# Differential attention: the order of maxima, combinations, exponentials and score products

## What was changed

Four things are altered. VectorE: the combination of unit u+1 stands between the first and the second maximum of unit u+2. ScalarE: after the copy of T(u) come the second exponential of unit u+1 and then the first of unit u+2; exponentials and copy no longer wait for their own end. TensorE: S(u+2, 0) stands before O(u), S(u+2, 1) after it. The slots of this stage are fixed: S(., 0) in slot 0, S(., 1) in slot 1, T in slot 2, O in slot 3; jobs elsewhere go on in turn, each from the slot after its predecessor's.

```diff
-    def job(self, *name):
+    def job(self, *name, slot=None):
         assert name not in self.jobs, name
-        self.jobs[name] = len(self.jobs)
+        n = self.next if slot is None else slot
+        self.jobs[name] = n, self.uses[n]
+        self.uses[n] += 1
+        self.next = (n + 1) % SLOTS
         return name
...
     for u in range(E_UNITS):
-        plan.job("T", "even", u)
+        plan.job("T", "even", u, slot=2)
         if u + 2 < E_UNITS:
-            plan.job("S", "even", u + 2, 0)
-            plan.job("S", "even", u + 2, 1)
-        plan.job("O", "even", u)
+            plan.job("S", "even", u + 2, 0, slot=0)
+        plan.job("O", "even", u, slot=3)
+        if u + 2 < E_UNITS:
+            plan.job("S", "even", u + 2, 1, slot=1)
...
-            exps(0)
-            exps(1)
+            exps(0, 0)
+            exps(0, 1)
+            exps(1, 0)
             for u in range(E_UNITS):
...
-                own(nc.scalar.activation(pt[:, u % 2, 0:n], v[:, 0:n], ACT.Copy), ev("T", "even", u))
+                own.free(nc.scalar.activation(pt[:, u % 2, 0:n], v[:, 0:n], ACT.Copy), ev("T", "even", u))
+                if u + 1 < E_UNITS:
+                    exps(u + 1, 1)
                 if u + 2 < E_UNITS:
-                    exps(u + 2)
+                    exps(u + 2, 0)
...
-            maxima(0)
-            maxima(1)
+            maxima(0, 0)
+            maxima(0, 1)
+            maxima(1, 0)
             combine(0)
-            for u in range(E_UNITS):
-                if u + 1 < E_UNITS:
-                    combine(u + 1)
+            maxima(1, 1)
+            for u in range(E_UNITS - 1):
                 if u + 2 < E_UNITS:
-                    maxima(u + 2)
+                    maxima(u + 2, 0)
+                combine(u + 1)
+                if u + 2 < E_UNITS:
+                    maxima(u + 2, 1)
...
                 if u + 2 < E_UNITS:
-                    scores(u + 2)
+                    scores(u + 2, 0)
                 v = begin("O", "even", u)
                 evacuated(pe, "T", "even", u)
...
                 end(mm, "O", "even", u)
+                if u + 2 < E_UNITS:
+                    scores(u + 2, 1)
```

More of the change, by code:

```diff
@@ L67, in __init__ @@
         self.jobs, self.pieces = {}, []
-    def job(self, *name):
+        self.uses, self.next = [0] * SLOTS, 0
+    def job(self, *name, slot=None):
         assert name not in self.jobs, name
-        self.jobs[name] = len(self.jobs)
+        n = self.next if slot is None else slot
+        self.jobs[name] = n, self.uses[n]
+        self.uses[n] += 1
+        self.next = (n + 1) % SLOTS
         return name
@@ L141, in make_plan @@
     for u in range(2):
-        plan.job("S", "even", u, 0)
-        plan.job("S", "even", u, 1)
+        for i in range(2):
+            plan.job("S", "even", u, i, slot=i)
     for u in range(E_UNITS):
-        plan.job("T", "even", u)
+        plan.job("T", "even", u, slot=2)
         if u + 2 < E_UNITS:
-            plan.job("S", "even", u + 2, 0)
-            plan.job("S", "even", u + 2, 1)
-        plan.job("O", "even", u)
+            plan.job("S", "even", u + 2, 0, slot=0)
+        plan.job("O", "even", u, slot=3)
+        if u + 2 < E_UNITS:
+            plan.job("S", "even", u + 2, 1, slot=1)
     for kt in range(4, 8):
@@ L497, in slot @@
         def slot(job):
-            n = jobs[job] % SLOTS
+            n = jobs[job][0]
             return ps[:, 2 * n:2 * n + 2, :].rearrange("p b n -> p (b n)")
@@ L504, in filled @@
         def filled(eng, *job):
-            n = jobs[job]
-            eng.wait_ge(s_mm[n % SLOTS], n // SLOTS + 1)
+            n, before = jobs[job]
+            eng.wait_ge(s_mm[n], before + 1)
             return slot(job)
         def evacuated(eng, *job):
-            n = jobs[job]
-            eng.wait_ge(s_ev[n % SLOTS], n // SLOTS + 1)
+            n, before = jobs[job]
+            eng.wait_ge(s_ev[n], before + 1)
         def ev(*job):
-            return s_ev[jobs[job] % SLOTS], jobs[job] // SLOTS + 1
+            return s_ev[jobs[job][0]], jobs[job][1] + 1
         def landed(eng, g):
@@ L814, in _, with exps @@
                 own(nc.scalar.activation(xth[:, kt, :], v[:, 0:TOK], ACT.Copy), s_xhi)
[L816 to L827, removed]
-            exps(0)
-            exps(1)
+            def exps(u, i):
+                n = keys(u // 4)
+                if i == 0 and u >= 3:
+                    filled(act, "T", "even", u - 3)
+                if i == 1 and u >= 2:
+                    act.wait_ge(s_comb, u - 1)
+                act.wait_ge(s_nb, 2 * u + i + 1)
+                st = soft[:, u % 4, :]
+                own.free(nc.scalar.activation(p1[:, u % 2, 0:n] if i else p0[:, u % 3, 0:n],
+                                              slot(("S", "even", u, i))[:, 0:n], ACT.Exp, bias=st[:, 2 + i:3 + i],
+                                              scale=E_SCALE, accum_out=st[:, 4 + i:5 + i]), ev("S", "even", u, i))
+            exps(0, 0)
+            exps(0, 1)
+            exps(1, 0)
             for u in range(E_UNITS):
@@ L1203, in _, with maxima @@
                 own(xt_low(("mix", "a", kt), kt, v[:, 0:TOK]), ev("mix", "a", kt))
-            def maxima(u):
+            def maxima(u, i):
                 st = soft[:, u % 4, :]
[L1207 to L1211, removed]
+                v = filled(dve, "S", "even", u, i)
+                own(nc.vector.tensor_reduce(st[:, i:i + 1], v[:, 0:keys(u // 4)], AX, ALU.max))
+                own(nc.vector.tensor_scalar(st[:, 2 + i:3 + i], st[:, i:i + 1], -E_SCALE, None, ALU.mult), s_nb)
             def combine(u):
@@ L1684, in begin @@
                 assert next(order) == job, job
-                n = jobs[job]
-                if n >= SLOTS:
-                    pe.wait_ge(s_ev[n % SLOTS], n // SLOTS)
+                n, before = jobs[job]
+                if before:
+                    pe.wait_ge(s_ev[n], before)
                 return slot(job)
             def end(ins, *job):
-                ins.then_inc(s_mm[jobs[job] % SLOTS], 1)
+                ins.then_inc(s_mm[jobs[job][0]], 1)
             added = []
@@ L1832, in _, with scores @@
                 evacuated(pe, "even", "bv", m)
-            def scores(u):
+            def scores(u, i):
                 m, h = u // 4, u % 4
@@ L1837, in scores @@
                 at_ = slice(P * m, P * m + P)
[L1838 to L1848, removed]
+                f = slice(64 * i, 64 * i + 64)
+                v = begin("S", "even", u, i)
+                for lo in range(0, keys(m), 512):
+                    hi = min(lo + 512, keys(m))
+                    mm = three(v[:, lo:hi], (qt_h[f, h, at_], qt_l[f, h, at_]), (kt_h[f, h, lo:hi], kt_l[f, h, lo:hi]),
+                               True, True)
+                end(mm, "S", "even", u, i)
+            for u in range(2):
+                scores(u, 0)
+                scores(u, 1)
             for u in range(E_UNITS):
```

## The computation

```python
def diff_attn_core(q, k, v, lam):
    s = jnp.einsum('bqhmd,bkhmd->bhmqk', q, k).astype(F32) * (B_HEAD_DIM ** -0.5)
    p = jax.nn.softmax(s, axis=-1)
    a = p[:, :, 0] - lam * p[:, :, 1]
    return jnp.einsum('bhqk,bkhd->bqhd', a.astype(v.dtype), v)
```

## Baseline

| | |
|---|---|
| median of 3 runs | 2132.48 us (2041.8 to 2138.52) |
| profiled execution | 2040.56 us, span 2038.8 us |
| PE (TensorE matmul) busy | 1725.0 us (85%) |
| DVE (VectorE) busy | 945.6 us (46%) |
| ACT (ScalarE) busy | 519.8 us (25%) |
| combinations of the stage (L1223) | 24, first starts at 353.8 us, last at 458.8 us |
| maxima of 768 keys (L1210), 374 to 462 us | x32, 30.6 us busy |
| exponentials (L825), 374 to 462 us | x33, 29.3 us busy, 27.2 us idle before them |
| granted TensorE clock | 0.50 from 352 to 374 us, 0.91 from 374 to 462 us |

### Its profile

The page is one execution under the profiler, slowest core; times in us unless marked ns, Lnnn a source line. Parts: engine busy times, 40 slices in busy tenths (PEclk is TensorE's granted clock), DMA queues, the critical chain, the costliest instruction groups (busy, mean ns, idle before and its releaser), DMA issues.

```text
span 2038.8 us, 22579 instructions
## 1 busy us (share of the span) xinstructions
PE 1725.0 (85%) x8276; PEld 1177.2 (58%) x8276; DVE 945.6 (46%) x1700; ACT 519.8 (25%) x862; POOL 150.0 (7%) x226
## 2 busy tenths in 40 slices
PE   6899997988797789898499699878589988989980
PEld 6688886776676546457478667657544433333330
DVE  4876455664486442435685855564431111111124
ACT  2322223661232223333332243212211110111111
POOL 1000000230001000000101000000000000000002
PEclk9899998798988889799799899879689999999996
DMA  8232351012414200204432300001659999999993
GB/s 327 83 139 110 114 210 39 11 37 83 165 45 158 98 1 21 83 32 163 163 124 105 143 21 1 1 0 50 247 222 423 423 422 423 423 423 423 422 418 130
DMA packets 55795, 353.06 MB, mean 173 GB/s; under 512 B 7408, under 2 KB 7664, under 8 KB 18720
## 3 DMA queue, kind: packets, MB, share of 16 engines
q1 hardware_dynamic: 43056, 306.88, 37.4%
q0 software_dynamic: 12656, 45.07, 6.0%
HBM read 332.26 MB, written 23.59 MB: 175 GB/s over the span
## 4 chain that ended last, share of the span: by engine, by line
PE 28%; DMA 13%; DVE 8%; SPq 2%; issue 1%; ACT 1%; POOL 0%; DVEq 0%; POOLq 0%; ACTq 0%
DMA early<-in_experts 9%; PE ps L2113 5%; PE ps L1730 3%; PE ps L1732 3%; PE ps L1731 3%; DMA raw<-in_experts 3%; PE ps L2134 2%; PE ps L1917 2%; PE ps L2018 2%; SPq L581 2%; PE ps L2094 2%; PE ps L1780 2%; PE ps L2040 1%; PE ps L2027 1%; PE ps L2065 1%
## 5 line engine op out<-in xcount | busy, mean ns | idle before, releaser
L1730 PE MATMUL ps<-whi,xth 128*128 128x512 f32 (+1 forms) x768 | 303.3, 395 | 27.1 <-DVE cq_f L1296 10.3
L1731 PE MATMUL ps<-wlo,xth 128*128 128x512 f32 (+1 forms) x768 | 300.4, 391 | 0.0
L1732 PE MATMUL ps<-whi,xtl 128*128 128x512 f32 (+1 forms) x768 | 300.0, 391 | 0.0
L1630 DVE TENSOR_TENSOR hid<-hid,ps 128x256 f32<-128x256 f32 x33 | 13.9, 421 | 369.9 <-ACT hid L1008 369.9
L1730 PEld LDWEIGHTS ps<-whi,xth 128*128 128x128 f32 x768 | 147.8, 192 | 59.5 <-DVE cq_f L1296 10.7
L1732 PEld LDWEIGHTS ps<-whi,xtl 128*128 128x128 f32 x768 | 147.7, 192 | 30.1
L1731 PEld LDWEIGHTS ps<-wlo,xth 128*128 128x128 f32 x768 | 147.9, 193 | 28.9
L2113 PE MATMUL ps<-early,xe_t 128*64 128x512 f32 x624 | 142.3, 596 | 13.8 <-DMA early<-in_experts 12.7
L1057 DVE TENSOR_TENSOR wlo<-raw,whi 128x2048 fp32r<-128x2048 f32 (+2 forms) x46 | 102.2, 2222 | 68.8 <-ACT whi L754 53.8
L1306 DVE TENSOR_REDUCE stat<-ps 128x1 f32<-128x768 f32 x64 | 61.3, 957 | 138.3 <-PE ps L1928 99.4
L754 ACT ACTIVATE whi<-raw 128x2048 fp32r<-128x2048 f32 (+2 forms) x46 | 85.6, 1860 | 146.2 <-PE ps L1732 53.3
(11 more groups left out here) (395 smaller groups left out, 2833.5 us busy)
## 6 DMA issues: line engine op xcount, KB each, us to landing
early<-in_experts SPq DMA_DIRECT2D x129, 1024.0 KB, 26.1
raw<-in_experts SPq DMA_DIRECT2D x54, 1024.0 KB, 25.9
raw<-in_ada SPq DMA_DIRECT2D x40, 1024.0 KB, 6.8
ring<-in_experts SPq DMA_DIRECT2D x15, 1024.0 KB, 27.7
raw<-in_even SPq DMA_DIRECT2D x14, 1024.0 KB, 4.9
raw<-in_second SPq DMA_DIRECT2D x10, 1024.0 KB, 4.9
pair_dram<-tmp POOLq DMA_DIRECT2D x66, 128.0 KB, 5.7
early<-in_ada SPq DMA_DIRECT2D x8, 1024.0 KB, 18.4
```

The lines of the kernel that those rows point to most:

```text
L1730: nc.tensor.matmul(v, a[0], b[0], start=first, stop=False)
L1731: nc.tensor.matmul(v, a[0], b[1], start=False, stop=False)
L1732: return nc.tensor.matmul(v, a[1], b[0], start=False, stop=last)
```

## On the chip

Change in run time: +0.57%.

The changed kernel took 2150.77 us (median of 7 runs, 2053.23 to 2159.49) against 2132.48 us before. The ratio is 1.0057, 95% interval 1.0037 to 1.0077: about 12 us slower. The time lies above the predicted range, and the direction is the opposite of the 3 us gain forecast.

A forecast was written before the change was run, and what follows sets the result against it. VectorE was expected to wait for TensorE in each large unit: 0.70 + 1.17 + 0.3 + 1.18 + 1.5 + 0.1 = 4.95 us against 5.14, 16 x 0.2 = 3 us saved. Predicted 2129 us, range 2034 to 2141.

The forecast's parts named there:

- predicted range: Whole kernel time: 2034 to 2141 us around 2129 us, taken from the spread of measured times of the same kernel.
- 3 us gain forecast: Differential attention, 16 large units: about 0.2 us of VectorE's 1.31 us idle time kept per unit, 3 us in all.
- The step that failed: Eight small units of the differential attention: no gain or loss put, since their work forms the same chain as large units.
- TensorE's own work: Large units: about 4.6 us each on TensorE, which would allow a gain of 8 us in all.
- The forecast chain: Small units: transposes, one score product, maximum and combination, the same chain as in large units; nothing put for it.
- The small terms: Freed self-waits of ScalarE and fixed PSUM slots in the differential attention: worth under 1 us.
- 4.95 us by a ring: Large unit: 0.70 transposes' weight loads, 1.17 product, 0.3 drain, 1.18 maximum, 1.5 combination, 0.1 back to TensorE; VectorE waits for TensorE.
- the 0.2 forecast: Large units: about 0.2 us gained per unit, out of VectorE's 1.31 us of idle time.
- The strongest case to the other side: Large units: ring through TensorE with copy and exponentials queued on ScalarE, 5.5 us each, costing 6 us, about 2138 us.

## Afterwards

### Why the prediction was wrong

Stage times here run from a GpSimd transfer just ahead of the differential attention to the stage's last post-processing. A small unit has 256 keys, a large one 768. The ring is the chain of work that leads from one combination to the next.

**The main cause.** The change makes TensorE set the pace from one unit to the next, and this stage begins with TensorE at half clock (granted 0.50). The stage took 128.05 us before and 141.24 us after. With only the old order put back, and the fixed slots and freed self-waits of the change kept, the stage took 129.40 us and the kernel 1.0003 times the time of before (0.9992 to 1.0015), where the change took 1.0057 times. So the order alone costs 11.8 us. With idle time of TensorE filled by useless matmuls, so that most small units ran at full clock, the two orders' stages took 123.89 (old) and 123.40 us (new), in one profile of each: the loss was gone. That makes the half clock the condition of the loss. Most of it, 7.5 us, falls in the first four large units, as the clock came back only in the fourth of them, later than in the old order.

**The step that failed.** For the eight small units the prediction put nothing, because the new order gives them the same chain as the large ones: transposes, one score product, maximum, combination. It took TensorE's own work as no limit (about 4.6 us of a large unit). Nothing was costed at the clock of these units, though the granted clock of 0.50 between 352 and 374 us stood in the profile before. At this clock the new order takes 3.64 us a unit and the old one 3.11 us. In the old order VectorE's idle time ends with the exponential, and the ring holds no TensorE work. In the new order TensorE has no idle time: transposes 0.61, first score product 0.94, product with the values 1.15 and second score product 0.94 us make the 3.64 us. At full clock the new order takes 2.73 us, with one of the useless matmuls in it, against 3.09 us. The sign of the change turns with the clock.

**What the step left out on TensorE.** The forecast chain alone would take about 3.4 us of a small unit at half clock (an estimate: from the start of the transposes, 367.50 us, to the end of the next combination, 370.81 us, and 0.06 us of hand-over); the queue of TensorE's own work makes it 3.64 us. That queue is longer than in the old order, for the same jobs: there the two score products stand together and overlap, 1.47 us for both, and here each takes 0.94 us by itself. How much of the loss comes from this and how much from the ring was not tested apart.

**What the step missed behind it: the clock's return.** Measured from the same transfer, the clock was back after 46 us before, after 50 us with the old order and fixed slots, after 53 us with the new order in the small units alone, and after 67.5 us with the whole change, in two profiles alike. Until then the first large units run at half clock, where TensorE has no idle time and sets the pace: one took 8.76 us, against 4.93 us at full clock. With the old order and fixed slots as the base, the changed kernel is 5.7 us behind at the combination of unit 7, the last small one, and 13.2 us at that of unit 11; the four large units between cost 7.5 us. The prediction took all 16 large units to run at full clock, from one unit near 411 us.

**The small terms.** The fixed slots and freed self-waits were put under 1 us. With the order put back they cost 1.35 us in the stage, since the second unit's first score product now waits for the first exponential (1.81 us of idle time at TensorE). In the whole time this does not show.

**What was right.** For a large unit at full clock the forecast was 4.95 us by a ring of combination, transposes, score product and maximum; it took 4.93 us, and VectorE's idle time ended with TensorE's score product. About each fourth unit took 5.33 us, so that the mean was 5.04 us from 415.37 to 470.84 (11 units) against 5.16 us before, a gain of 0.12 us a unit instead of the 0.2 forecast. Against the old order with fixed slots these 11 units gave back 1 us.

**The sum.** Against the old order with fixed slots, in this order of the units: +5.7 us to the last small unit (1.8 of it at the start, where the combination of unit 1 now waits for a score product of unit 2 behind unit 0's transposes; 1.6 over the next four units; 1.3 and 1.1 us in the last two small ones), +7.5 us in the four large units that follow, -1.0 us in the large units at full clock to unit 22, -0.3 us at the end: 11.8 us (the terms are rounded). With 1.35 us for the slots it is the 13.2 us between the two traces.

The strongest case to the other side that was named, 5.5 us per large unit from queueing on ScalarE, did not occur: at full clock the large units took 4.93 to 5.34 us. It had the direction and the ring through TensorE right and the cause wrong.

The Trainium skill, TensorE: Matmul & The Clock Gate, in the section on the HAM clock gate, says that the throttled state is the default and that activity releases it, between two rates. This case's rows agree on the two levels, 0.50 and 1.00 (1.2 and 2.4 GHz), and on the fall without activity: TensorE was idle from 337.7 to 347.2 us, and the clock fell near 343 us. They bear out the release less plainly: the clock stayed at 0.50 through 30 us in which the profile has TensorE busy throughout.

**What stays open.** Why the clock comes back 17.5 us later with the whole new order than with the old one is not settled: TensorE looks busy almost without a gap in both. It was shown only that it follows the order, in the small units and in the first large ones together. With the old order the score products overlap on TensorE while the clock is low, and with the whole new order none do from unit 2 on; whether that has to do with it was not tested. Nor is the longer fourth unit explained.

### What to carry to other kernels

Before an order is changed so that another engine joins the ring, read the granted clock of the very stretch, not of a unit picked from the calm middle: here the ring without TensorE did not feel its clock, and the order in which TensorE set the pace paid at half clock (+0.55 us a unit at 0.50, -0.36 us at 1.00). This stage follows 9.5 us of idle time of TensorE and started at half clock. Add up the engine's own work at that clock, too, and look whether the new order pulls apart jobs that overlapped (here two score products: 1.47 us together, 0.94 us each apart). Test an order at both clocks: filling the idle time with useless matmuls is a cheap way to tell a bad order from a bad clock, if the profile shows where the filling held the clock and where not.

### What the runs showed of the hardware

In a second profile of the changed kernel TensorE stayed at a granted clock of 0.50 for 30 us (376 to 406 us) in which the profile has it busy for 30.00 of 30.00 us, while in the kernel before it rose at 384 us. The rows do not tell what brought it back. In a kernel that switched from the old to the new order among the large units, one wait of 1.35 us for a copy, up to 398.64 us, stood just ahead of another fall of the clock, with means of 0.92 and 0.87 in the two stretches of 8 us around it. At half clock two score products of 256 keys, one from partitions 0 to 63 and one from 64 to 127, overlapped when they stood next to each other: both were done in 1.47 us, against 0.94 us for one alone.
